# An S5, pooling and mixture-of-experts layer: who builds the S5 matrices, and in what order TensorE works

## The diff under test

GpSimd's adding up of the squares and its building of `hc` are taken out. TensorE sums the squares itself, by eight accumulating products of 256 columns with a matrix of ones, four after the fourth and four after the fifth block of the first projection. VectorE builds the four quarters of `hc` with `build_hc` after `gb`: one between the copies of `gbt`, one after them, two after the reciprocal that releases GpSimd's pooling branch. `gb_ready` now counts quarters, so TensorE can transpose the first half before the second is built. On TensorE projections 1, 2, 3 and 4 move behind the first transposes, K, V and V's transposes, and ScalarE's copies follow that order.

```diff
 # GpSimd
-            pool.wait_ge(s.sq_x, 2)
-            link(tt(sqx[:, 0:4], sqx[:, 0:4], sqx[:, 4:8], ALU.add))
-            link(tt(sqx[:, 0:2], sqx[:, 0:2], sqx[:, 2:4], ALU.add))
-            tt(sqx[:, 0], sqx[:, 0], sqx[:, 1], ALU.add).then_inc(s.sq_sum, 1)
...
-            for g0 in (0, n8):
...
-                    tt(o, of_c(a, g0), of_pow(part, g0), ALU.mult)
-                    link(tt(t3, of_c(b, g0), of_pow(1 - part, g0), ALU.mult))
-                    last = tt(o, o, t3, ALU.add)
...
             pool.wait_ge(s.v_full, 2)
+            pool.wait_ge(s.hc_ready, 1)
             nc.gpsimd.memset(acc[:, :], 0.0).then_inc(s.sz_zero, 1)
 # ScalarE: the copy of projections 0 and 1 moves behind the second gbt copy,
 # the copy of V ahead of that of K transposed
...
 # VectorE
-            dve.wait_ge(s.sq_sum, 1)
+            dve.wait_ge(s.ss_x, 1)
             dve.wait_ge(s.ld_cs, 16)
...
+                    TT(o, o, t4, ALU.add if r else ALU.subtract).then_inc(s.gb_ready, 1)
+                    dve.wait_ge(s.gb_ready, g0 // 4 + r + 1)
+            def build_hc(g0, part):
...
+                TT(o, of_c(a), of_pow(part), ALU.mult)
+                link(TT(t3, of_c(b), of_pow(1 - part), ALU.mult))
+                last = TT(o, o, t3, ALU.add)
...
+                if n == 1:
+                    build_hc(0, 0)
                 if n == 2:
                     dve.wait_ge(s.k_out, 1)
...
-            v.reciprocal(rb_x[:, :], rb_x[:, :]).then_inc(s.rbx_ready, 1)
-            dve.wait_ge(s.hc_ready, 1)
+            build_hc(0, 1)
             dve.wait_ge(s.vt_full, 1)
             for r in range(2):
                 last = v.tensor_copy(vt_sb[:, 2:4, r], vt_src(1, r))
             last.then_inc(s.vt_out, 1)
+            v.reciprocal(rb_x[:, :], rb_x[:, :]).then_inc(s.rbx_ready, 1)
+            build_hc(8, 0)
+            build_hc(8, 1)
 # TensorE
-                if k == 3:
+                if k == 3 or k == 4:
                     pe.wait_ge(s.ld_cst, 16)
-                    pe.wait_ge(s.sq_sum, 1)
-                    mm(ps[:, 6, 0:TOK], ones, sqx[:, 0, :], start=True, stop=True).then_inc(s.ss_x, 1)
+                    pe.wait_ge(s.sq_x, k - 2)
+                    for m in range(4 * k - 12, 4 * k - 8):
+                        last = mm(ps[:, 6, 0:TOK], ones, sqx[:, m, :], start=(m == 0), stop=(m == NK - 1),
+                                  skip_group_check=True)
+                    if k == 4:
+                        last.then_inc(s.ss_x, 1)
...
             project(0)
-            project(1)
 # transposes of z (u)
-            project(2)
-            pe.wait_ge(s.gb_ready, 1)
-            pe.wait_ge(s.z_ready, 1)
+            pe.wait_ge(s.gb_ready, 2)
 # four transposes of gb
+            project(1)
             pe.wait_ge(s.u_ready, 1)
+            pe.wait_ge(s.gb_ready, 4)
 # K, four more transposes of gb
-            project(3)
-            pe.wait_ge(s.k_skip, 1)
-            # ... transposes of K
+            project(2)
 # V
-            project(4)
+            pe.wait_ge(s.k_skip, 1)
+            # ... transposes of K
+            project(3)
 # transposes of V
+            project(4)
             project(5)
             project(6)
```

More of the change, by code:

```diff
@@ L91, in __init__ @@
         self.sq_x = sem("sq_x")
-        self.sq_sum = sem("sq_sum")
         self.ss_x = sem("ss_x")
@@ L276, in build_program @@
         sqx = r3(acc[:, :], NK)
-        tmp_p = at(acc, 0, 1024)
         bbar = [at(acc, 1024 + 256 * i, 256) for i in range(2)]
@@ L430, in _ @@
             tt = nc.gpsimd.tensor_tensor
-            pool.wait_ge(s.sq_x, 2)
-            link(tt(sqx[:, 0:4], sqx[:, 0:4], sqx[:, 4:8], ALU.add))
-            link(tt(sqx[:, 0:2], sqx[:, 0:2], sqx[:, 2:4], ALU.add))
-            tt(sqx[:, 0], sqx[:, 0], sqx[:, 1], ALU.add).then_inc(s.sq_sum, 1)
[L439 to L448, removed]
-            for g0 in (0, n8):
-                t3 = tmp_p.rearrange("p (g j h) -> p g j h", g=n8, j=L8)
-                for part, (a, b) in enumerate(((c_pos[0], c_neg[1]), (c_neg[0], c_neg[1]))):
-                    o = hc[part].rearrange("p (g j h) -> p g j h", g=NP, j=L8)[:, g0:g0 + n8]
-                    tt(o, of_c(a, g0), of_pow(part, g0), ALU.mult)
-                    link(tt(t3, of_c(b, g0), of_pow(1 - part, g0), ALU.mult))
-                    last = tt(o, o, t3, ALU.add)
[L457 to L461, removed]
             pool.wait_ge(s.gbt_full, 8)
@@ L542, in _ @@
             last.then_inc(s.z_ready, 1)
[L545 to L550, removed]
             act.wait_ge(s.ut_full, 1)
@@ L558, in _ @@
                 if n == 1:
+                    act.wait_ge(s.pads, 1)
+                    act.wait_ge(s.proj_full, 1)
+                    for k in range(2):
+                        src = ps[:, 2, k * TOK:(k + 1) * TOK].rearrange("p (j c) -> p j c", j=L8)
+                        last = A(in_time(pool_p, PADT)[:, k], src, ACT.Copy)
+                    last.then_inc(s.proj_out, 1)
                     act.wait_ge(s.k_full, 1)
                     A(k_sb[:, :, :], ps[:, 6, :].rearrange("p (g s) -> p g s", g=4), ACT.Copy).then_inc(s.k_out, 1)
+            act.wait_ge(s.vt_full, 1)
+            for r in range(2):
+                last = A(vt_sb[:, 0:2, r], vt_src(0, r), ACT.Copy)
+            last.then_inc(s.vt_out, 1)
             act.wait_ge(s.kt_full, 1)
@@ L563, in _ @@
               ps[:, 7, :].rearrange("p (g q s) -> p g q s", g=4, q=4), ACT.Copy).then_inc(s.kt_out, 1)
[L564 to L568, removed]
             act.wait_ge(s.v_full, 1)
@@ L815, in _, with of_pow, of_c @@
                     link(TT(t4, of_b(1), of_pow(1 - r), ALU.mult))
[L816 to L821, removed]
+                    TT(o, o, t4, ALU.add if r else ALU.subtract).then_inc(s.gb_ready, 1)
+                    dve.wait_ge(s.gb_ready, g0 // 4 + r + 1)
+            def build_hc(g0, part):
+                t3 = spf.rearrange("p (g j h) -> p g j h", g=8, j=L8)
+                def of_pow(r):
+                    return pw[:, r, 1:9, g0:g0 + 8].rearrange("p j g -> p g j").unsqueeze(3).to_broadcast([P, 8, L8, H])
+                def of_c(c):
+                    return r3(c, NP)[:, g0:g0 + 8, :].unsqueeze(2).to_broadcast([P, 8, L8, H])
+                a, b = ((c_pos[0], c_neg[1]), (c_neg[0], c_neg[1]))[part]
+                o = hc[part].rearrange("p (g j h) -> p g j h", g=NP, j=L8)[:, g0:g0 + 8]
+                TT(o, of_c(a), of_pow(part), ALU.mult)
+                link(TT(t3, of_c(b), of_pow(1 - part), ALU.mult))
+                last = TT(o, o, t3, ALU.add)
+                if (g0, part) == (8, 1):
+                    last.then_inc(s.hc_ready, 1)
+                    dve.wait_ge(s.hc_ready, 1)
+                else:
+                    link(last)
             dve.wait_ge(s.xg_ready, NK)
@@ L1163, in _ @@
                 transpose_gb(n)
-            project(3)
-            pe.wait_ge(s.k_skip, 1)
-            for g4 in range(4):
-                last = nc.tensor.transpose(ps[:, 7, g4 * P:(g4 + 1) * P], k_sb[:, g4, :], ident)
-            last.then_inc(s.kt_full, 1)
+            project(2)
             pe.wait_ge(s.gbt_act, 4)
@@ L1176, in _ @@
             last.then_inc(s.vt_full, 1)
-            project(4)
+            pe.wait_ge(s.k_skip, 1)
+            for g4 in range(4):
+                last = nc.tensor.transpose(ps[:, 7, g4 * P:(g4 + 1) * P], k_sb[:, g4, :], ident)
+            last.then_inc(s.kt_full, 1)
+            project(3)
             pe.wait_ge(s.vt_out, 2)
```

## What the kernel has to compute

```python
hn = rmsnorm(x, norm_mix[l])
proj = hn @ w_in[l]
u, p, bg, cg, hv = jnp.split(proj, splits, axis=-1)
...
ar = mag * jnp.cos(li * step)
ai = mag * jnp.sin(li * step)
bbar_r = kr[..., None] * bre - ki[..., None] * bim
bbar_i = kr[..., None] * bim + ki[..., None] * bre
bu_r = jnp.einsum('blgh,gph->blgp', ug, bbar_r)
bu_i = jnp.einsum('blgh,gph->blgp', ug, bbar_i)
_, _, h_r, h_i = lax.associative_scan(_complex_linear_combine, (a_r, a_i, bu_r, bu_i), axis=1)
y = (jnp.einsum('blgp,ghp->blgh', h_r, c_re) - jnp.einsum('blgp,ghp->blgh', h_i, c_im))
...
x = x + mixed @ w_out[l]
x = x + moe_ffn(rmsnorm(x, norm_ffn[l]), router_w[l], router_b[l], w_gate_up[l], b_gate_up[l], w_down[l], b_down[l])
```

## Baseline

| | us |
|---|---|
| median of 3 runs | 1110.14 (1110.0 to 1110.45) |
| span of the profiled execution | 1107.0 |
| TensorE busy | 1020.7 (92%) |
| VectorE busy | 303.2 (27%) |
| ScalarE busy | 116.1 (10%) |
| GpSimd busy | 63.9 (6%) |

### Its profile

How to read it: one execution, slowest core, us unless ns; L and a number is a source line. 1 busy time by engine, 2 the same in 40 slices (tenths; PEclk the granted TensorE clock), 3 DMA queues, 4 the chain that set the end, 5 groups by cost and what they waited for, 6 DMA issues and landing times.

```text
span 1107.0 us, 14184 instructions
## 1 busy us (share of the span) xinstructions
PE 1020.7 (92%) x5458; PEld 424.6 (38%) x5458; DVE 303.2 (27%) x578; ACT 116.1 (10%) x202; POOL 63.9 (6%) x42
## 2 busy tenths in 40 slices
PE   7468999999999999999999999999999989999995
PEld 5465553434333343434343434343433324333331
DVE  6959442212031211212212122120312112112122
ACT  3023420000010101000000000000101010001002
POOL 2953200000000000000000000000000000000000
PEclk9879999999999999999999999999999999999999
DMA  9512969999999999999999999999999999999994
GB/s 353 211 40 82 369 257 403 420 378 424 413 422 415 420 417 418 419 415 422 413 422 412 422 414 421 415 419 418 418 419 414 422 413 422 412 423 414 422 415 190
DMA packets 78135, 421.66 MB, mean 381 GB/s; under 512 B 6816, under 2 KB 6816, under 8 KB 45184
## 3 DMA queue, kind: packets, MB, share of 16 engines
q1 hardware_dynamic: 76736, 417.89, 92.5%
q0 software_dynamic: 384, 1.97, 0.5%
q10 hardware_dynamic: 992, 1.49, 0.5%
HBM read 419.09 MB, written 1.05 MB: 380 GB/s over the span
## 4 chain that ended last, share of the span: by engine, by line
PE 71%; SPq 9%; DVE 9%; DMA 7%; ACT 2%; issue 1%; DVEq 0%; ACTq 0%
PE ps L1341 31%; PE ps L1377 16%; SPq L407 9%; DMA ring<-w_dn 7%; PE ps L1387 6%; PE ps L1327 5%; PE ps L1350 4%; PE ps L1369 2%; PE ps L1108 1%; ACT arena L668 1%; PE ps L1364 1%; DVE arena L814 1%; DVE arena L1031 1%; DVE arena L854 1%; DVE arena L815 1%
## 5 line engine op out<-in xcount | busy, mean ns | idle before, releaser
L1341 PE MATMUL ps<-ring,arena 128*64 128x512 f32 x1536 | 342.1, 594 | 0.0
L1341 PEld LDWEIGHTS ps<-ring,arena 128*64 128x64 f32 x1536 | 107.5, 137 | 205.6 <-issue 201.7
L1377 PE MATMUL ps<-ring,arena 128*64 128x512 f32 x768 | 172.2, 594 | 3.3 <-DMA ring<-w_dn 3.3
L1022 DVE TENSOR_SCALAR arena<-ps 128x512 f32<-128x512 f32 x32 | 22.1, 692 | 449.3 <-PE ps L1341 449.3
L1377 PEld LDWEIGHTS ps<-ring,arena 128*64 128x64 f32 x768 | 55.9, 137 | 114.1 <-issue 100.5
L1341 PE MATMUL ps<-arena 128*64 128x512 f32 x384 | 85.1, 592 | 0.0
L1031 DVE COPY arena<-ps 64x512 f32<-64x512 f32 x32 | 22.2, 694 | 226.7 <-PE ps L1377 226.7
L1387 PE MATMUL ps<-arena 128*128 128x512 f32 x128 | 62.3, 618 | 12.7 <-DVE arena L1031 12.7
L1327 PEld LDWEIGHTS ps<-arena,xn 128*128 128x128 f32 x512 | 58.4, 192 | 11.7 <-DVE acc L1037 11.3
L1327 PE MATMUL ps<-arena,xn 128*128 128x128 f32 x512 | 61.4, 278 | 0.0
L1350 PE MATMUL ps<-bias,arena 128*64 128x512 f32 x256 | 60.4, 592 | 0.0
(11 more groups left out here) (260 smaller groups left out, 645.9 us busy)
## 6 DMA issues: line engine op xcount, KB each, us to landing
ring<-w_gu SPq DMA_DIRECT2D x192, 1024.0 KB, 22.9
ring<-w_dn SPq DMA_DIRECT2D x96, 1024.0 KB, 18.5
arena<-w_gu SPq DMA_DIRECT2D x48, 1024.0 KB, 21.1
arena<-w_dn SPq DMA_DIRECT2D x24, 1024.0 KB, 20.4
prm<-w_gu SPq DMA_DIRECT2D x16, 1024.0 KB, 20.3
prm<-w_dn SPq DMA_DIRECT2D x8, 1024.0 KB, 20.9
ring<-w_in SPq DMA_DIRECT2D x6, 1024.0 KB, 16.8
ring<-w_out SPq DMA_DIRECT2D x4, 1024.0 KB, 17.8
```

Of the source, the lines that this page charges most:

```text
L1022: TS(gsb[i], ps[:, 2 + 2 * i, :], LIMIT, None, ALU.min).then_inc(s.g_ready, 1)
L1341: last = mm(ps[64 * h:64 * h + 64, 2 + 2 * e + b, :], xtg[:, k, 64 * e:64 * e + 64], slot(n)[:, FE * b + 512 * h:FE * b + 512 * h + 512], ...
L1377: last = mm(ps[64 * h:64 * h + 64, 7, :], act_t[e][:, (kf % 4) * P + (kf // 4) * 64:(kf % 4) * P + (kf // 4) * 64 + 64], r3(slot(n), 2)[:, ...
```

## Forecast, written ahead of the run

The prediction took the kernel to be bound by VectorE at the change. The scan's first copy was to start near 73 us instead of 82.09, 9 us earlier, so 1110.1 - 9 = 1101 us, range 1095 to 1106.

## Measured

The kernel now needs 1.0% less time.

The changed kernel takes 1098.73 us (1097.78 to 1099.68, 4 runs) against 1110.07 us, a ratio of 0.9898 with a 95% interval of 0.9884 to 0.9912. The profiled execution spans 1096.0 us; that of before spanned 1107.0.

What follows compares the result with a forecast made beforehand.

Steps and rivals of the forecast that it cites:

- The main cause: Building B and C: VectorE alone needs about 29 us for twenty-four operations instead of 33; B ends near 47.7, not 63.7.
- The sum of squares on TensorE: Before B: VectorE waits for eight products of 0.70 us, 5.6 us in all, going on near 26 us against 20.3.
- The 33.4: Forecast start of B in us, 2.3 us later than before, with about 4 us of GpSimd's interference gone.
- The term that was mis-sized: Ahead of the scan: last two C quarters, 7 us alone, plus 6 us for taking turns with GpSimd's pool branch.
- The scan did not quite keep its length: Between the scan's first copy and the restart of the expert loads: 21 us of scan were to stay unchanged.
- The end follows the front stage: Behind the scan: chain unchanged, expert DMA queues full, restart hangs on the scan's outputs; the end moves by the same 9 us.
- The way to slower: VectorE's operations stay near 3 us, twenty-four take 72 us, scan 14 us later, kernel about 1124 us; slower given 0.05.

## Review

### Why the prediction was right, and where its sums were off

- **The main cause.** The forecast said that VectorE's products of 1024 columns take 3 us only because GpSimd's run beside them, and that VectorE alone would build both sets, the input matrices B and the output matrices C, in less time than the two engines together. That is what happened: 1.22 us each instead of about 3, and B ready at 46.8 us instead of 63.6, a lead of 16.8 us at that point. With GpSimd kept busy by twelve sums that nothing uses, the changed kernel went from 1098.7 to 1118.7 us and VectorE's products back to 2.8 to 2.9 us; with the C matrices put back on GpSimd it took 1114.8 us.
- **A rule that fits.** The Trainium skill, page "SBUF — State Buffer", section "Who interferes with whom", says that a VectorE instruction with two inputs in SBUF contends with a GpSimd instruction that reads SBUF, and not with one that only writes there. The traces agree: beside a GpSimd memset of 3.51 us VectorE's products stayed at 1.22 and 1.23 us, beside its pooling products they took up to 2.54. The same section calls the port pair that the two share an exclusive lock; here a product of VectorE (1.2 us alone) and one of GpSimd (2.0 us) side by side took 3.0 us per pair, close to the sum, which is taking turns with a small overlap. The runs show the turns, and not what in the chip makes them.
- **The sum of squares on TensorE was rightly seen as a cost.** TensorE now adds up the squares, and VectorE waits for it. The forecast let VectorE go on near 26 us and start B at 33.4. It went on at 25.05 and started B at 32.20. A product with ones took 0.5 us in a row of four, not the 0.70 us of the one product seen before, 1.6 us less over the eight; TensorE's lower granted clock in this profile (0.50 from 9.7 to 13 us, 1.00 before the change) gave some 0.7 us of it back. The 33.4 was also added up wrongly: 26, plus the 10.8 us that the stretch to B took before, less the 4 us of interference, is 32.8. With the sums put back on GpSimd the kernel took 1094.6 us, so this part costs 4.1 us of the gain.
- **TensorE's order** brought a smaller share: with the old order put back alone, the kernel took 1102.0 us, 3.3 us more than the change. The new order and the squares on TensorE without the rest, C left on GpSimd, lose: 1114.8 us against 1110.4 before.
- **The term that was mis-sized** is the 6 us added because the last two quarters of C, the last work ahead of the scan, run beside GpSimd's pooling branch. The six operations took 11.0 us (59.24 to 70.3) where six take 7.3 alone (32.20 to 39.5): 3.7 us. The forecast had 13 us for them from about 60 us on, and so the scan near 73; it started at 70.46.
- **The scan did not quite keep its length.** From its first product to its last sum it took 22.0 us (71.55 to 93.6) against 21.1 before: the pooling branch now reaches further into it, and its first product took 1.12 us where one undisturbed takes 0.27. So of the 11.6 us by which the scan starts earlier, 10.9 remain at the restart of the stream of expert weights.
- **The end follows the front stage, as forecast.** From the issue of the first expert load that waits for the scan's outputs, the span was 996.9 us before and 996.8 after, and within 1 us of that in four more kernels. The forecast of 1101 us was 2.3 us above the 1098.7 measured: the scan started 2.5 us earlier than forecast and 0.7 was lost in it, and what is left is within the spread of the runs (1097.78 to 1099.68).
- **The way to slower was priced too low.** It had VectorE keep its 3 us with GpSimd gone, and the scan start 14 us later. Twenty-four operations of 3 us from 33.4 us on end near 105 us, so by its own terms the scan would have started at least 23 us later and the kernel taken about 1133 us, not 1124. VectorE's 1.22 us ruled it out.

Not tried: the pooling branch released only after the last quarter of C. The trace shows 3.7 us of taking turns there, but the branch would then end later, and whether TensorE's projections and branch products behind it would still fit ahead of the scan's end is open.

### What to carry to other kernels

In this kernel VectorE alone did all the products faster than VectorE and GpSimd side by side. When two engines show the same long time per operation while they run side by side, look for one that ran when the other was idle: if it is shorter by about the other's time, they may be taking turns, and work that nobody needs, put on one of them, shows it. If they do, giving the slower one half of the work buys nothing: try the whole on the faster one, and give the other work that only writes (the memset here cost VectorE nothing), or that falls where the first is waiting. And undo each part of a change alone: here a part that looks like more of the same, moving the squares off GpSimd, ate 4.1 us of what the other two brought.

### What was not expected of the hardware

- With C put back on GpSimd, a copy of 16 columns on VectorE took 2.01 us, as long as the GpSimd product beside it (2.02 us), while the next copy took 0.16 us: what is held up pays what is left of GpSimd's operation, whatever its own size. The copy has one input, so two inputs are not needed for it.
- TensorE's products with ones took 0.50 us each in accumulating groups of four (1.99 us), against 0.70 us for a single one, all at a granted clock of 1.00.
- GpSimd's operations get longer by the same rule: the pooling sum over 542 columns took 1.95 us beside VectorE's products and 1.09 us without them.
